# A fused two-layer trunk kernel on eight cores: the last two steps of each half of the down-projection done block by block, their results taken up two per place

### What does this kernel compute?

```python
def conv_ffn(x, w_up, conv_w, conv_b, w_down):
    S = x.shape[1]
    u = x @ w_up                                   # 1024 -> 2 * 2816
    up = jnp.pad(u, ((0, 0), (CONV_WIDTH - 1, 0), (0, 0)))
    u = sum(up[:, j:j + S] * conv_w[j] for j in range(CONV_WIDTH)) + conv_b
    gate, val = jnp.split(u, 2, axis=-1)
    return (jax.nn.silu(gate) * val) @ w_down      # 2816 -> 1024
...
        y = conv_ffn(x, ...)
        x = layer_norm(DEEPNORM_ALPHA * x + y, ln_ffn_g[layer], ln_ffn_b[layer])
```

### What was edited?

Three edits:

1. `DOWN_PLACE`: step 20 of the first half moves from slot 2 of the next tile to slot 3, where step 21 stands; step 42 (step 20 of the second half) moves from slot 21 to slot 22, where step 43 stands.
2. `down`: steps 20 and 21 are done together, block by block: for k = 0 both steps, then k = 1, and so on. Bank k is complete after 2 (k + 1) of these eight matmuls. The call for j == 21 only makes its waits; `down_done` goes up by 2 at the last matmul.
3. `trunk_vector`: residuals two per place, in slots 4 and 5 for the first half and in slots 23 and 24 for the second.

```diff
 DOWN_PLACE.update({22 + j: 51 + j * 16 // 22 for j in range(22)})
+DOWN_PLACE.update({20: DOWN_PLACE[21], 42: DOWN_PLACE[43]})
...
         if d % 2 == 0:
             e.wait_ge(s.wd_loaded[g % NWD], 16 * (g // NWD + 1))
+        if j == 21:
+            return
         for k in range(4):
             if j == 0 and (tt or n):
                 e.wait_ge(s.down_added, 8 * tt + 4 * n + k - 3)
-            t = e.matmul(f.ps[3 + k][:, :], f.hT[:, (tt * 22 + j) % HROWS, k * 128:(k + 1) * 128], f.wd[g % NWD][:, d % 2, :],
-                         start=j == 0, stop=j == 21)
-            if j == 21 and k < 3:
+            for i in ((20, 21) if j == 20 else (j,)):
+                if i == 21 and n == 0 and k == 0:
+                    e.wait_ge(s.h_ready, 22 * tt + 22)
+                t = e.matmul(f.ps[3 + k][:, :], f.hT[:, (tt * 22 + i) % HROWS, k * 128:(k + 1) * 128], f.wd[g % NWD][:, i % 2, :],
+                             start=i == 0, stop=i == 21)
+            if j == 20 and k < 3:
                 t.then_inc(s.down_summed, 1)
-        t.then_inc(s.down_done, 1)
+        t.then_inc(s.down_done, 2 if j == 20 else 1)
...
-            if 4 <= sl < 8:
-                residual(tt - 1, 0, sl - 4)
+            if sl in (4, 5):
+                residual(tt - 1, 0, 2 * sl - 8)
+                residual(tt - 1, 0, 2 * sl - 7)
...
-            if 23 <= sl < 27:
-                residual(tt - 1, 1, sl - 23)
+            if sl in (23, 24):
+                residual(tt - 1, 1, 2 * sl - 46)
+                residual(tt - 1, 1, 2 * sl - 45)
```

### What does the profiler show before the change?

One profiled execution on the slowest core, in us unless ns is written; L12 is line 12 of the kernel. 1 busy time (PEld: TensorE's weight loads), 2 busy tenths in 40 slices (PEclk: granted clock), 3 DMA queues, 4 the chain that ended last, 5 costly groups with the idle time before them and its releaser, 6 DMA issues.

```text
span 3292.8 us, 71761 instructions; the slowest of 8 cores (3269.2 to 3292.8 us)
## 1 busy us (share of the span) xinstructions
PE 2939.7 (89%) x22136; PEld 1705.9 (52%) x22136; DVE 2118.0 (64%) x3705; ACT 1904.6 (58%) x4549; POOL 938.1 (28%) x1452
## 2 busy tenths in 40 slices
PE   2778888899999958999999999999999999999995
PEld 1555667777788823444444444444444444444442
DVE  3544455444444427687877878778777777777774
ACT  1333454555666635576676676766766666666652
POOL 2444354434433321022222222222221211211212
PEclk8888999999999978999999999999999999999998
DMA  9665544433211066223223233374243323323312
GB/s 165 80 96 87 101 90 89 94 85 72 60 50 38 28 145 165 58 56 100 90 73 98 75 84 106 92 179 119 74 114 100 108 66 100 106 68 97 100 58 93
DMA packets 251921, 301.07 MB, mean 91 GB/s; under 512 B 106400, under 2 KB 209056, under 8 KB 250016
## 3 DMA queue, kind: packets, MB, share of 16 engines
q1 hardware_dynamic: 230576, 229.62, 23.0%
q0 software_dynamic: 20976, 66.87, 14.4%
HBM read 311.91 MB, written 85.98 MB: 121 GB/s over the span
## 4 chain that ended last, share of the span: by engine, by line
PE 78%; issue 6%; DVE 6%; ACT 4%; POOL 3%; DMA 2%; another core or an unknown queue 0%; DVEq 0%; POOLq 0%; ACTq 0%; SPq 0%
PE psb L1116 33%; PE psb L1130 18%; PE psb L368 6%; PE psb L363 4%; PE psb L388 3%; PE psb L389 3%; PE psb L533 3%; PE psb L402 3%; DMA win<-w_in 1%; ACT y L1201 1%; DVE y L1285 1%; POOL G L870 1%; DVE y L1277 1%; DVE xr L1306 1%; PE psb L1104 1%
## 5 line engine op out<-in xcount | busy, mean ns | idle before, releaser
L1116 PE MATMUL psb<-xT,wup 128*128 128x512 bf16 x5632 | 1340.5, 384 | 25.4 <-DVE y L1285 19.6
L1116 PEld LDWEIGHTS psb<-xT,wup 128*128 128x128 bf16 x5632 | 549.8, 99 | 664.0 <-issue 58.2
L1277 DVE SCALAR_TENSOR_TENSOR y<-psb,cw,y 128x510 f32<-128x510 f32 x704 | 523.5, 744 | 427.3 <-ACT y L1201 423.3
L1130 PE MATMUL psb<-wd,hT 128*128 128x512 bf16 x2816 | 719.3, 382 | 73.5 <-DVE xr L1306 68.3
L743 ACT ACTIVATE PT<-psb 128x512 bf16<-128x512 f32 (+3 forms) x576 | 317.3, 560 | 452.4 <-PE psb L389 294.0
L1285 DVE SCALAR_TENSOR_TENSOR y<-psb,cw,y 128x511 f32<-128x511 f32 x704 | 525.4, 746 | 39.0 <-DVE y L1277 2.9
L1201 ACT ACTIVATE y<-psb,cw 128x512 f32<-128x512 f32 x704 | 543.4, 772 | 1.2 <-issue 0.2
L1130 PEld LDWEIGHTS psb<-wd,hT 128*128 128x128 bf16 x2816 | 276.1, 98 | 424.3 <-issue 105.8
L1200 ACT ACTIVATE hal<-psb 128x2 f32<-128x2 f32 x704 | 118.7, 169 | 570.2 <-PE psb L1116 556.9
L388 PE MATMUL psb<-qT,knT 128*128 128x128 bf16 x2112 | 304.6, 223 | 78.3 <-POOL qT L877 62.3
L389 PE MATMUL psb<-qT,krT 128*128 128x128 bf16 x2112 | 305.3, 224 | 0.5 <-issue 0.5
(11 more groups left out here) (219 smaller groups left out, 3473.1 us busy)
## 6 DMA issues: line engine op xcount, KB each, us to landing
wd<-wdn_bf SPq DMA_DIRECT2D x352, 256.0 KB, 2.9
xr<-x SPq DMA_DIRECT2D x96, 512.0 KB, 3.9
x<-xr SPq DMA_DIRECT2D x64, 512.0 KB, 3.1
xb<-x POOLq DMA_DIRECT2D x96, 256.0 KB, 4.5
wup_bf<-w_up POOLq DMA_DIRECT2D x16, 1408.0 KB, 15.9
wup<-wup_bf SPq DMA_DIRECT2D x88, 256.0 KB, 5.6
out<-xr SPq DMA_DIRECT2D x32, 512.0 KB, 3.0
wdn_bf<-w_dn POOLq DMA_DIRECT2D x8, 1408.0 KB, 13.1
```

What stands on the lines that cost most here:

```text
L1116: t = e.matmul(shared_bank(f, "up", tt, sl)[:, :], f.wup[:, q, jj * 128:(jj + 1) * 128], f.xT[tt % 2][:, q, :], start=q == 0, stop=q == 7)
L1130: t = e.matmul(f.ps[3 + k][:, :], f.hT[:, (tt * 22 + j) % HROWS, k * 128:(k + 1) * 128], f.wd[g % NWD][:, d % 2, :], start=j == 0, stop=j ...
L1277: v.scalar_tensor_tensor(y[:, 2:TT], p[:, 0:TT - 2], cw[:, jj, 0:1], y[:, 2:TT], op0=ALU.mult, op1=ALU.add).then_inc(own.sem, own.one())
```

### What were the times without the change?

| | us |
|---|---|
| four times of the kernel before | 3290.41, 3296.99, 3652.62, 3740.18 |
| their median | 3474.81 |
| the profiled execution | 3294.36 |
| its span on the slowest core (core 1) | 3292.8 |
| spans of the eight cores | 3269.2 to 3292.8 |
| mean granted TensorE clock of the eight cores | 0.960 to 0.967 |

### What was expected?

The prediction took TensorE's waits for late residuals as the bound: 65.9 us of waits plus 18.7 us of clock spells make 84.6 us off 3294.36 us, so 3210 us, range 3196 to 3236.

### Faster or slower?

The changed kernel takes 3217.35 us (median of 7 times, 3205.39 to 3671.64) against 3294.38 us for the kernel before (median of 10). The profiled execution took 3207.22 us; the forecast was 3210. In 15 of the 40 executions of the kernel before and in 6 of the 16 of the changed one a die or both ran at a lowered clock for part or all of the span (0.81 to 0.82 on the cores of die 0 at 3671.64 us); the ratios here leave those out.

A forecast was written before the change was run, and what follows sets the result against it.

The forecast's parts named there:

- What bounds it: Trunk: TensorE, 89% busy, waits 68.3 us in 44 waits for residuals standing late in VectorE's order.
- Slot 7, tiles 1 and 10 to 15: First-half seam, 7 times: the 2.80 us wait of the fourth down matmul goes wholly, 19.6 us.
- Slot 26: Second-half seam, 15 times: the 2.84 us wait goes, less 0.1 us new bank wait each, 41.1 us gained.
- Slot 7, tiles 2 to 9: Seam beside pooling, 8 times: 1.33 us wait goes, up starts 0.60 to 0.75 us later; 5.2 us gained.
- Block order and moved step: Down-projection steps 20, 21 and 42, 43: no sum comes late; cost 0, bounds 0 and 1.7 us a seam.
- Sum of the waits: All seams of the trunk together: 19.6 + 41.1 + 5.2 = 65.9 us less waiting.
- The clock: Trunk: 11 half-clock spells behind removed waits go too, 1.7 us each, 18.7 us.
- A: Rival, trunk clock: waits go but half-clock spells stay; 3228 us, chance 0.09.
- B: Rival, every seam: residuals delay taps by 1.2 us and ups wait for the shared bank; 3250 us, chance 0.06.
- C: Rival, seams: VectorE waits for the block-ordered step's sums, fourth residual as late as before; about 3290 us, chance 0.03.
- D: Rival, trunk: denser matmuls lower the granted clock for long; 3718 us at clock 0.8, chance 0.04.
- The total: Whole kernel: 84.6 us off the profiled execution's 3294.36 us, giving 3210 us, 2.6% less; chance 0.78.

The follow-up runs named there:

- four at once: All four residuals of each half in one place (slots 4 and 23), against the changed kernel; ratio to the kernel before 0.9765, in a second run 0.9770.

### Why was the prediction right?

- *What bounds it.* Shown: the kernel with pairs alone takes away the waits for residuals and with them the time; the block order alone takes away neither.
- *Slot 7, tiles 1 and 10 to 15.* 19.6 us forecast. The late starts there (a matmul's start less the start before it, less the step between them at the full clock) sum to 19.9 us before and to none after.
- *Slot 26.* 41.1 us forecast, 41.4 found: 43.1 us of late starts before (three seams wait twice, which the 15 x 2.84 left out), 1.7 after. The new wait at the up of slot 27 was taken as 0.1 us everywhere; it is 0.21 in tiles 2 to 9, the upper bound, and 0 in the others.
- *Slot 7, tiles 2 to 9.* 5.2 us forecast, 5.7 found: the two late starts of 0.97 and 1.33 us became one of 1.58, so the up moved by 0.61 us, at the near end of 0.60 to 0.75.
- *Block order and moved step.* Cost 0 forecast within 0 and 1.7 us a seam; shown by the two kernels that do one without the other: the trunks differ by 0 to 2 us with pairs and by 2.5 without.
- *Sum of the waits.* 65.9 us forecast, 19.9 + 41.4 + 5.7 = 67.0 found.
- *The clock.* 18.7 us forecast, as an inference. The count was one short: I began it at 1990 us, and core 1 has a twelfth spell at 1351, behind the wait at slot 7 of tile 1. All twelve are gone, 20.4 us. On the mean of the cores it is 9.5 x 1.7 = 16 us, and 67 + 16 = 83 stands against the 83.8 us by which the trunk got shorter. That the spells come with the waits is now shown by the kernels run: none in the four profiles whose holes stay under 1.5 us and stand alone, 3 to 5 a core with the waits at slot 7 left, 8 to 12 with those at slot 26 or both, 15 or 16 with longer ones. How many come at a given wait was taken from the trace and not explained; that part of the forecast is a count, and it held for this core better than for one with 8.
- *The rivals.* A (spells stay) and B (the bank takes over at all seams) and C (VectorE waits for sums) are refuted by the changed profile. With four at once the ups wait for a bank at slot 26 too (0.72 us on core 0), but still only in tiles 2 to 9; B had it at every seam. D (the denser matmuls bring a lasting lower clock) is not borne out: with TensorE busy all through a tile the clock reads 1.00, and executions with a lowered die are as frequent before as after (the counts stand with the result).
- *The total.* The profiled executions differ by 87.1 us where 84.6 were forecast. That it comes within 3 us is partly luck: the trunk's first up starts anywhere between 1180 and 1201 us on the cores of the two profiles, and core 7, not core 1, was the slowest this time.

### What carries over to other kernels?

When a fast engine waits at a seam for a slow one, look at where the awaited instruction stands in the slow engine's queue before looking at how long it takes: here the same residuals, moved ahead of the taps of one or two places, gave 2.6%. Move it only as far as its slack asks for, because everything that it passes is late by its length; the next wait is found by asking which buffer those passed instructions free. A repeated hole in a matmul stream costs more than its length when the clock falls behind it; count these spells per hole before pricing its removal.

### What was not expected of the hardware?

Behind a hole of about 2.8 us in the matmul stream the clock fell to 1.2 GHz in some tiles and not in others: in the kernel before none between 1355 and 2055 us on core 1, at the same holes that brought one each later. Behind holes of about 5 us in two pieces it fell every time (15 tiles on eight cores), and for 6.8 us in most tiles rather than 3.4. And in the kernel with four at once two or three holes within 6 us, from 0.5 to 2.3 us long, brought a spell on every core once or twice; on cores 5 and 7 the three were of 0.8 to 1.2 us, where single ones of 1.43 us brought none in the 16 core profiles of the changed kernel.
